# The mixer's closing norm spread over three engines

**Profile.** The page is one execution under the profiler, slowest core; times in us unless marked ns, Lnnn a source line. Parts: engine busy times, 40 slices in busy tenths (PEclk is TensorE's granted clock), DMA queues, the critical chain, the costliest instruction groups (busy, mean ns, idle before and its releaser), DMA issues. The chain is left out here.

```text
span 3371.0 us, 36520 instructions
## 1 busy us (share of the span) xinstructions
PE 2312.2 (69%) x13236; PEld 1189.2 (35%) x13236; DVE 1995.0 (59%) x4963; ACT 891.9 (26%) x2054; POOL 1347.4 (40%) x911
## 2 busy tenths in 40 slices
PE   4998999878565656555565565489887855565555
PEld 2677577766111111111111111157687711111111
DVE  2344702452777777787778775334613667778775
ACT  1213822223222222222222221122543322222221
POOL 1223053333444444444444443123165544444441
PEclk7999999989777776777777777589998877667776
DMA  6612022314999999999999999472134299999996
GB/s 248 234 51 100 2 77 87 111 64 167 421 421 420 422 421 421 421 421 421 421 419 411 421 421 391 164 294 100 51 112 144 102 409 421 421 421 421 421 421 285
DMA packets 140344, 978.02 MB, mean 290 GB/s; under 512 B 18048, under 2 KB 19106, under 8 KB 23684
## 3 DMA queue, kind: packets, MB, share of 16 engines
q0 software_dynamic: 110592, 805.36, 57.6%
q1 hardware_dynamic: 26496, 165.03, 13.3%
q10 hardware_dynamic: 3076, 5.30, 0.4%
HBM read 974.48 MB, written 1.15 MB: 289 GB/s over the span
## 5 line engine op out<-in xcount | busy, mean ns | idle before, releaser
L1632 PE MATMUL ps<-arena 64*64 64x512 f32 x6144 | 1134.2, 875 | 810.2 <-ACT arena L1386 808.7
L1332 POOL DMA_INDIRECT arena<-in_peer_rows,arena x768 | 890.9, 1160 | 1018.9 <-PE ps L1632 924.0
L1528 DVE SCALAR_TENSOR_TENSOR arena<-arena 128x1024 f32<-128x1024 f32 x768 | 935.2, 1224 | 397.6 <-DMA arena<-in_peer_rows,arena 396.0
L1632 PEld LDWEIGHTS ps<-arena 64*64 64x64 f32 x6144 | 262.0, 179 | 1678.8 <-ACT arena L1386 1353.4
L595 POOL TENSOR_TENSOR mixer_w_low<-arena,mixer_w_high 128x2048 fp32r<-128x2048 f32 x66 | 308.6, 4676 | 514.3 <-ACT mixer_w_high L616 514.3
L1413 ACT ACTIVATE arena<-arena 128x2 f32<-128x2 f32 x384 | 78.1, 203 | 978.1 <-DVE arena L1528 977.5
L1386 ACT ACTIVATE arena<-ident,arena 128x64 f32<-128x64 f32 x768 | 225.3, 340 | 406.1 <-DVE arena L1553 406.1
L340 PE MATMUL ps<-mixer_h_high,mixer_w_high 128*128 128x512 f32 (+1 forms) x704 | 154.1, 363 | 30.5 <-PEq L163 20.7
L616 ACT ACTIVATE mixer_w_high<-arena 128x2048 fp32r<-128x2048 f32 x66 | 125.8, 1907 | 90.8 <-PEq L962 90.8
L340 PE MATMUL ps<-mixer_h_low,mixer_w_high 128*128 128x512 f32 (+1 forms) x704 | 142.3, 346 | 0.0
L340 PEld LDWEIGHTS ps<-mixer_h_high,mixer_w_high 128*128 128x128 f32 x704 | 115.8, 196 | 70.1 <-issue 54.2
(11 more groups left out here) (226 smaller groups left out, 3081.0 us busy)
## 6 DMA issues: line engine op xcount, KB each, us to landing
arena<-in_w_in SPq DMA_DIRECT2D x54, 1024.0 KB, 4.8
arena<-in_w_ada SPq DMA_DIRECT2D x48, 1024.0 KB, 8.8
arena<-in_peer_w_q SPq DMA_DIRECT2D x16, 1024.0 KB, 4.8
arena<-in_peer_rows,arena POOLq DMA_INDIRECT x768, 23.0
arena<-in_w_out SPq DMA_DIRECT2D x8, 1024.0 KB, 4.7
arena<-mod SPq DMA_DIRECT2D x12, 512.0 KB, 7.4
arena<-in_na_bias SPq DMA_DIRECT2D x2, 2048.0 KB, 9.6
arena<-in_w_br_a SPq DMA_DIRECT2D x4, 1024.0 KB, 4.8
```

The source lines that it names most:

```text
L1332: pool.indirect_dma_start(out=rows[buf_of(n)], out_offset=None, in_=table, in_offset=bass.IndirectOffsetOnAxis(ap=idx[:, t % 2, s:s + 1], ...
L1528: dve.scalar_tensor_tensor(out=rows[b][:, 0:D], in0=rows[b][:, 0:D], scalar=1.0, in1=h2[:, t, :], op0=ALU.mult, op1=ALU.mult, accum_out=ac ...
L1632: ins = pe.matmul(acc(t)[side, bank, :], diag[own, n % ND, :], rows[b][own, D + half * 512:D + (half + 1) * 512], start=n % SLOTS == 0, st ...
```

**Timings so far.**

| what | value |
|---|---|
| median of the timed runs | 3373.31 us |
| the profiled execution, its own time | 3372.84 us |
| its span in the profile | 3371.0 us |
| VectorE busy | 1995.0 us (59%) |
| GpSimd busy | 1347.4 us (40%) |
| ScalarE busy | 891.9 us (26%) |
| TensorE matmuls busy | 2312.2 us (69%) |
| last operation of the mixer in layer 0 ends | 700.63 us |
| first operation of the peer stage in layer 0 | 701.97 us |

**Task.**

```python
def layer_norm(x, g, b):
    xf = x.astype(jnp.float32)
    mu = jnp.mean(xf, axis=-1, keepdims=True)
    var = jnp.mean(jnp.square(xf - mu), axis=-1, keepdims=True)
    return ((xf - mu) * lax.rsqrt(var + LN_EPS) * g + b).astype(x.dtype)

for l in range(DEPTH):                      # DEPTH = 2, D_MODEL = 1024
    ...
    y, yc = mixer_sublayer(h, hc, need_ctx, ...)     # ends in m @ w_out[l]
    x = layer_norm(ALPHA * x + g1 * y, ln1_g[l], ln1_b[l])
    h = x * (1.0 + sc2) + sh2
    x = layer_norm(ALPHA * x + g2 * peer(h, ...), ln2_g[l], ln2_b[l])
    if need_ctx:                            # layer 0 only: the same for ctx
        ctx = layer_norm(ALPHA * ctx + cg1 * yc, ln1_g[l], ln1_b[l])
        hc = ctx * (1.0 + csc2) + csh2
        ...
```

**Patch.** VectorE keeps the residual, the statistics, the reciprocal, the gain and the shift. The scaling becomes one ScalarE activation with scale 1/sd and bias -mean/sd; VectorE computes that bias with one operation on 128x1. The second modulation's two passes over each tile go to GpSimd. VectorE's order changes too: the gain and the shift of tile t-1 come after the statistics of tile t. `mv` and `sd` get a column for each tile.

```diff
 # GpSimd, after its last block_low
+            pool.wait_ge(low_ready, N_BLOCKS - AHEAD)
+            pool.wait_ge(mod2_in, 32 * NS)
+            for t in range(NQT):
+                pool.wait_ge(norm_done, t + 1)
+                pool.tensor_tensor(h2[:, t, :], x[:, t, :], mod2[:, 0, t // 2, :], ALU.mult).then_inc(scaled, 1)
+                pool.wait_ge(scaled, t + 1)
+                pool.tensor_tensor(h2[:, t, :], h2[:, t, :], mod2[:, 1, t // 2, :], ALU.add).then_inc(h2_done, 1)
+                pool.wait_ge(h2_done, t + 1)
 # ScalarE
             for t in range(NQT):
                 act.wait_ge(var_ready, t + 1)
-                act.activation(sd[:], mv[:, 1:2], ACT.Sqrt, bias=S["eps_ln"][:]).then_inc(sd_ready, 1)
+                act.activation(sd[:, t:t + 1], mv[:, t, 1:2], ACT.Sqrt, bias=S["eps_ln"][:]).then_inc(sd_ready, 1)
+                r = resid[:, t % 2]
+                act.wait_ge(scale_ready, t + 1)
+                act.activation(r, r, ACT.Identity, scale=sd[:, t:t + 1], bias=offset[:, t:t + 1]).then_inc(spread_done, 1)
 # VectorE
-            for t in range(NQT):
+            def residual(t):
                 dve.wait_ge(out_ps, t + 1)
                 r = resid[:, t % 2]
                 y = ps[:, 2 * t:2 * t + 2, :].rearrange("p a b -> p (a b)")
                 dve.tensor_tensor(r, y, g1[:, t // 2, :], ALU.mult).then_inc(res_ready, 1)
                 dve.wait_ge(res_ready, t + 1)
                 step(dve.scalar_tensor_tensor(out=r, in0=x[:, t, :], scalar=ALPHA, in1=r, op0=ALU.mult, op1=ALU.add))
-                layer_norm_tail(dve, root, step, r, stats[:], mv[:], sd[:], ln_g, ln_b, x[:, t, :]).then_inc(norm_done, 1)
+                step(dve.bn_stats(stats[:, 0, :], r[:, 0:512]))
+                step(dve.bn_stats(stats[:, 1, :], r[:, 512:1024]))
+                dve.bn_aggr(mv[:, t, :], stats[:].rearrange("p a b -> p (a b)")).then_inc(var_ready, 1)
+
+            def spread(t):
+                dve.wait_ge(sd_ready, t + 1)
+                step(dve.reciprocal(sd[:, t:t + 1], sd[:, t:t + 1]))
+                dve.scalar_tensor_tensor(out=offset[:, t:t + 1], in0=mv[:, t, 0:1], scalar=-1.0, in1=sd[:, t:t + 1],
+                                         op0=ALU.mult, op1=ALU.mult).then_inc(scale_ready, 1)
+
+            def gained(t):
+                r = resid[:, t % 2]
+                dve.wait_ge(spread_done, t + 1)
+                step(dve.tensor_tensor(r, r, ln_g, ALU.mult))
+                dve.tensor_tensor(x[:, t, :], r, ln_b, ALU.add).then_inc(norm_done, 1)
                 dve.wait_ge(norm_done, t + 1)
 
-                dve.wait_ge(low_ready, N_BLOCKS - AHEAD)
-                dve.wait_ge(mod2_in, 32 * NS)
-                step(dve.tensor_tensor(h2[:, t, :], x[:, t, :], mod2[:, 0, t // 2, :], ALU.mult))
-                step(dve.tensor_tensor(h2[:, t, :], h2[:, t, :], mod2[:, 1, t // 2, :], ALU.add))
+            for t in range(NQT):
+                residual(t)
+                spread(t)
+                if t:
+                    gained(t - 1)
+            gained(NQT - 1)
```

More of the change, by code:

```diff
@@ L341, in split_product @@
     return last
[L344 to L353, removed]
 def mixer(l, S):
@@ L427, in mixer @@
     nmax, rsum = sbn("nmax", [P, 4]), sbn("rsum", [P, 4])
-    stats, mv, sd = sbn("stats", [P, 2, 6]), sbn("mv", [P, 2]), sbn("sd", [P, 1])
+    stats, mv, sd = sbn("stats", [P, 2, 6]), sbn("mv", [P, NQT, 2]), sbn("sd", [P, NQT])
+    offset = sbn("offset", [P, NQT])
     blocks = [("in", c0 + SC * i) for c0 in (X0, X1, XV, QB) for i in range(2)] + [("in", KVB)]
@@ L477, in mixer @@
                                                          sem("sd_ready"), sem("norm_done"))
+    scale_ready, spread_done, scaled = sem("scale_ready"), sem("spread_done"), sem("second_modulation_scaled")
+    h2_done = sem("h2_done")
     dve_step = sem("dve_step")
@@ L925, in _ @@
                 low_of_merged(j)
-            dve.wait_ge(vec_in, 16 * (NS + 2))
-            for t in range(NQT):
+            def residual(t):
                 dve.wait_ge(out_ps, t + 1)
@@ L934, in _ @@
                 step(dve.scalar_tensor_tensor(out=r, in0=x[:, t, :], scalar=ALPHA, in1=r, op0=ALU.mult, op1=ALU.add))
-                def root(ins):
-                    ins.then_inc(var_ready, 1)
-                    dve.wait_ge(sd_ready, t + 1)
-                layer_norm_tail(dve, root, step, r, stats[:], mv[:], sd[:], ln_g, ln_b, x[:, t, :]).then_inc(norm_done, 1)
-                dve.wait_ge(norm_done, t + 1)
-                dve.wait_ge(low_ready, N_BLOCKS - AHEAD)
-                dve.wait_ge(mod2_in, 32 * NS)
-                step(dve.tensor_tensor(h2[:, t, :], x[:, t, :], mod2[:, 0, t // 2, :], ALU.mult))
-                step(dve.tensor_tensor(h2[:, t, :], h2[:, t, :], mod2[:, 1, t // 2, :], ALU.add))
+                step(dve.bn_stats(stats[:, 0, :], r[:, 0:512]))
[11 more added lines that the diff above has]
+                dve.tensor_tensor(x[:, t, :], r, ln_b, ALU.add).then_inc(norm_done, 1)
+                dve.wait_ge(norm_done, t + 1)
+            dve.wait_ge(vec_in, 16 * (NS + 2))
+            for t in range(NQT):
[4 more added lines that the diff above has]
+            gained(NQT - 1)
             dve.wait_ge(norm_done, NQT)
```

**Outcome.** About level: a run takes 0.40% more time than it did.

| | before | after |
|---|---|---|
| median of ten runs | 3373.18 us (3369.88 to 3381.47) | 3386.43 us (3381.75 to 3397.67) |
| the profiled execution, its own time | 3372.84 us | 3397.67 us |
| its span in the profile | 3371.0 us | 3395.8 us |
| layer 0: last tile's first VectorE pass begins | 690.03 | 692.75 |
| layer 0: first operation of the peer stage | 701.97 | 712.94 |

The ratio is 1.0040 with a 95% interval of 1.0027 to 1.0053: 13 us more by the medians, 9 to 18 us by the interval. The two tails grew by 8.25 and 8.27 us, 16.5 us together, which lies inside that interval.

A forecast was written before the change was run, and what follows sets the result against it. TensorE paces the mixer's closing stage, so only the tail after the last product counts: 697.5 + 9.4 + 2.5 = 709.4 against 700.6, 8.8 us per layer, 17.6 us in all; forecast 3391 us, range 3384 to 3396.

The forecast's parts named there:

- nearest rival: Closing-stage tail: VectorE and GpSimd passes overlap instead of queueing; end at 706.9, loss 12.6 us; no separate chance given.
- Only the last tile's tail counts: Mixer's closing stage, both layers: earlier tiles' work hides behind TensorE's matmuls; only what follows the last tile's product counts.
- The sum of the tail: Layer 0, after the last product: 697.5 + 9.4 + 2.5 = 709.4 against 700.6, 8.8 us more per layer.
- The two engines do not overlap on such operands: Last tile's gain and shift: two VectorE passes, 2.5 us, stand in line with 9.4 us of GpSimd passes.
- GpSimd's price: Second modulation on GpSimd: 2.35 us per 128x1024 pass, four passes for two tiles, 9.4 us.
- The strongest way to the other side: GpSimd runs modulation passes at VectorE's 1.23 us and overlaps: loss 3.7 us, 3377 us; within 0.2%, chance 0.05.
- ScalarE's scaling is hidden: Last tile's scaling on ScalarE, 1.06 us, hides beneath VectorE's two passes for the previous tile, which run to 697.5.
- The stages after the barrier move as they are: Peer stage onward, behind the barrier: should move as they are.

**Why the prediction was right.**

The forecast was 3391 us, between 3384 and 3396, slower with a chance of 0.93. Measured were 3386.43 us against 3373.18 us, a ratio of 1.0040 (1.0027 to 1.0053). The mechanism was right; two terms of the sum were mis-sized, and the time alone would not have decided between the forecast and its nearest rival, as told below.

**The main cause, outright:** the change lengthens the chain behind the last output product, which nothing hides, because a barrier follows. This tail grew from 11.94 to 20.19 us in layer 0 and from 11.91 to 20.18 us in layer 1, 16.5 us in all. Most of it is the order: the gain and shift of the second-last tile were put behind the last tile's statistics, so that tile's modulation on the slower GpSimd also came into the tail. With that order alone undone, the tails were 14.92 and 15.68 us: 9.8 of the 16.5 us were gone. Of the 6.8 us left, GpSimd's slower passes account for most: with only the modulation moved to GpSimd the tails grew by 5.4 us.

**Only the last tile's tail counts: held.** In the kernel before, VectorE already waited for TensorE ahead of the last tile. In layer 0 it waited 4.21 us after the change in place of 0.92 us. Work was taken off VectorE where it had slack.

**The sum of the tail: held in its parts, a little too large.** The forecast was a chain to the last pass's end of 19.4 us (690.03 to 709.4); it measured 18.87 us, against 10.60 before. In layer 0 it is made up so:

| part of the tail | us | how it was measured |
|---|---|---|
| statistics, root and bias of the last tile, gain and shift of the one before, hand-over to GpSimd | 7.45 | 692.75 to 700.20 |
| GpSimd on the second-last tile, undisturbed | 4.84 | with gain and shift reading PSUM, 699.75 to 704.59 |
| the two engines in each other's way | 1.82 | 6.66 us from 700.20 to 706.86, less 4.84 |
| GpSimd on the last tile | 4.76 | 706.86 to 711.62 |

The forecast had 11.9 us from the start of the last tile's gain to the end, four GpSimd passes and two VectorE passes in one line. It was 11.53 us (700.09 to 711.62). A pass that had to wait ended 2.19 us (GpSimd) or 1.08 us (VectorE) after the other engine's, where it takes 2.34 or 1.23 us undisturbed; that it makes ready while it waits is an inference from this. Another 0.13 us of the forecast too much lay ahead of that point.

**The two engines do not overlap on such operands: held.** The forecast read this from one row of the kernel before, where a VectorE pass ended just after a GpSimd pass. The timed runs don't decide it: passes side by side would have made the loss 12.6 us in place of 17.6, and the interval of 9 to 18 us holds both; the median's 13 us lies even nearer to 12.6. The tails, 16.5 us, and the rows decide it. With both VectorE inputs in SBUF, GpSimd's first pass, VectorE's shift and GpSimd's second pass took 3.31, 3.24 and 3.20 us; with the scaled tile in PSUM, so that only one VectorE input lay in SBUF, they took 2.35, 1.22 and 2.34 us, each layer's tail fell by 1.8 us, and the two tails grew by 12.9 us over the kernel before. The Trainium skill states the rule (SBUF — State Buffer, "Who interferes with whom"): a VectorE instruction with two SBUF inputs contends with a GpSimd instruction that reads SBUF, and the one that issues second blocks fully. The trace agrees, with the numbers just given, but for some 0.15 us by which the waiting pass ended sooner than a pass begun only then would.

**GpSimd's price: held.** 2.35 us for 128x1024 was taken from a subtraction in the peer stage; multiply and add took 2.34 us undisturbed, 2.42 us from start to start, against 1.23 us on VectorE. The strongest way to the other side, GpSimd at VectorE's speed, is excluded by this. The Trainium skill's comparison (GPSIMD Engine Reference, section 3.1) has GpSimd take 1.96 times as long on 2048 float32 elements of a two-input add; here the ratio is 2.34 / 1.23 = 1.9.

**ScalarE's scaling is hidden: held, and mis-sized.** The forecast took 1.06 us from a ScalarE copy of equal size; with scale and bias from memory it took 1.24 us, still under VectorE's 2.5 us. Left exposed, it lengthened the tail by only about 0.6 us, since it replaces a 0.81 us VectorE pass: hiding it was not worth a reordering that costs 4.5 to 5.3 us per layer.

**The stages after the barrier move as they are: not settled to the microsecond.** In the profiled execution the stretch between the two tails was 4.91 us longer. With the tails adding 16.5 us and the timed medians 13 us, no loss beyond the tails is needed; where the 4.91 us arose is not shown. The forecast median was 4.6 us too high; the oversized tails make 1.1 us of that (17.6 against 16.5), and the rest is within the timed runs' uncertainty.

The parts do not simply add. The modulation moved to GpSimd, with nothing else changed, cost 2.9 and 2.5 us of tail in the two layers; the new order with ScalarE's scaling, the modulation left on VectorE, cost 4.3 us each. Together they cost 8.3 us, since the order also sends a second tile through GpSimd inside the tail and onto VectorE's last passes.

**What to carry to other kernels.**

When tiles come at the pace of another engine, look at what runs after the last one: spreading a chain over engines shortens nothing there if each pass waits for the one before and takes as long, and an engine twice as slow lengthens it. Deferring a tile's work behind the next tile's, to hide a hand-over, puts a whole extra tile's share into the tail; compare the wait for the other engine (here 1.3 us) with that share (here 4.5 to 5.3 us). Before giving VectorE's neighbouring passes to GpSimd, see whether both will read SBUF at once with two VectorE inputs there; if one input could be put into PSUM, as the scaled tile was here, they ran side by side (1.22 and 2.35 us).

**What was not expected of the hardware.**

The wait between the two engines falls on whichever began second, and a small shift of the schedule turns it from harmless to costly. In the kernel with only the order undone, GpSimd's pass began 0.16 us after VectorE's residual in layer 0 and took 3.27 us, off the path. In layer 1 the residual began while GpSimd was busy and took 2.00 us in place of 1.23, on the path. These 0.77 us are the difference between the two layers' tails, 0.76 us. A VectorE pass that had to wait ended 1.08 or 1.09 us after the GpSimd pass, whenever it had begun, so its duration tells only how early it began. The 128x1024 VectorE passes with one input in PSUM took 1.22 or 1.23 us beside GpSimd in all four traces where GpSimd had the modulation.
